# The first pair of an own tile's recurrence, moved into the down-projection of the tile before

## What was changed

The own tiles' pair 0 of the recurrence is worked before the tile begins. For the second to fourth own tile it is done within the second half of the down-projection of the tile before; for the first own tile it stands among its `z` chunks. Every later pair comes one round earlier, so round 3 has none. The two 128-channel groups of pair 0 are held in the space of `h_tok`. The transposes of the next norm move from the second half's first block to the first half's last. The weights `lx` 0 are loaded once more for each of the three boundaries.

```diff
@@ buffers
-    def xcf(ch):
+    def xcf(ti, ch):
+        if ti >= F0 and ch < 2:
+            return h_tok[ch][:, :].bitcast(F32)
         return gen[:, 8 + 2 * ((ch // 2) % 2) + ch % 2, :]
@@ TensorE, own_tile
-            lx_pair(ti, 0, lw, 3)
+            lx_pair(ti, 0 if ti == F0 else 1, lw, 3)
...
+            if ti == F0:
+                ri(ti, 0)
+                ri(ti, 1)
+                lx_pair(ti, 1, lw, 3)
...
-            ri(ti, 0)
-            ri(ti, 1)
+            ri(ti, 2)
+            ri(ti, 3)
             y_diag(ti, 0)
             for r in range(3):
                 state_in(ti, r)
-                if r == 1:
+                if r == 0:
                     lk, lw = weights(ti, "lx", 1)
-                lx_pair(ti, r + 1, lw, 0)
+                if r < 2:
+                    lx_pair(ti, r + 2, lw, 0)
...
-                ri(ti, 2 * r + 2)
-                ri(ti, 2 * r + 3)
+                if r < 2:
+                    ri(ti, 2 * r + 4)
+                    ri(ti, 2 * r + 5)
@@ TensorE, down-projection
-                        if h == 1 and ti + 1 < NT:
-                            if kb == 0:
-                                norm_T(1, ti + 1, i, i)
-                            if kb == 1 and i == 3:
-                                dt_in(ti + 1, 0)
-                            if kb == 2 and i == 2:
-                                decays(ti + 1, 1)
+                        if ti + 1 == NT:
+                            continue
+                        if (h, kb) == (0, 2):
+                            norm_T(1, ti + 1, i, 4 + i)
+                        if (h, kb, i) == (1, 0, 0):
+                            dt_in(ti + 1, 1)
+                        if (h, kb, i) == (1, 0, 1):
+                            lk, lw = weights(ti, "lx", 0)
+                            lx_pair(ti + 1, 0, lw, 1)
+                        if (h, kb, i) == (1, 1, 0):
+                            decays(ti + 1, 0)
+                        if (h, kb) == (1, 1) and i > 1:
+                            ri(ti + 1, i - 2)
@@ ScalarE, own_tile: rounds
-            lru_gates(ti, 0)
+            lru_gates(ti, 1)
             for r in range(4):
-                lru_exps(ti, r)
                 if r < 3:
-                    lx_in(ti, r + 1)
-                lru_roots(ti, r)
+                    lru_exps(ti, r + 1)
+                    if r < 2:
+                        lx_in(ti, r + 2)
+                    lru_roots(ti, r + 1)
@@ ScalarE, down-projection (after the first half's squares)
                 if h == 0 and ti + 1 < NT:
                     dt_out(ti + 1)
+                    lx_in(ti + 1, 0)
                     decays_out(ti + 1)
+                    lx_cast(ti + 1, 0)
+                    lru_gates(ti + 1, 0)
+                    lru_exps(ti + 1, 0)
+                    lru_roots(ti + 1, 0)
@@ VectorE, own_tile
-            lx_conv(ti, 0)
+            lx_conv(ti, 0 if ti == F0 else 1)
+            if ti == F0:
+                lru_ix(ti, 0)
+                lx_conv(ti, 1)
+                lru_b(ti, 0)
+                lru_scan(ti, 0)
...
+            lru_y(ti, 0)
             for r in range(4):
-                lru_ix(ti, r)
+                if r < 3:
+                    lru_ix(ti, r + 1)
                 state(ti, r)
                 y_sum(ti, r)
                 if r < 3:
-                    lx_conv(ti, r + 1)
+                    if r < 2:
+                        lx_conv(ti, r + 2)
                     mask(ti, r + 1)
-                lru_b(ti, r)
-                lru_scan(ti, r)
+                    lru_b(ti, r + 1)
+                    lru_scan(ti, r + 1)
                 y_norm(ti, r)
                 if r < 3:
...
-                lru_y(ti, r)
+                    lru_y(ti, r + 1)
@@ VectorE, down-projection
             if ti + 1 < NT:
                 norm_h(1, ti + 1, 0)
                 norm_h(1, ti + 1, 1)
+                for j in range(NJ):
+                    norm_out(ti + 1, j)
+                    if j < 2:
+                        norm_h(1, ti + 1, j + 2)
             for j in DOWN_J:
                 dve.wait_ge(*on("dn_q", ti, 0, j))
                 TT(dw0[j], bank[j], rowb[:, R_PN2:R_PN2 + 512], ALU.mult)...
             if ti + 1 < NT:
-                for j in range(NJ):
-                    norm_out(ti + 1, j)
-                    if j < 2:
-                        norm_h(1, ti + 1, j + 2)
                 dt_bias(ti + 1)
                 dt_a(ti + 1)
+                lx_conv(ti + 1, 0)
                 decays(ti + 1)
+                lru_ix(ti + 1, 0)
+                lru_b(ti + 1, 0)
+                lru_scan(ti + 1, 0)
             for i, j in enumerate(DOWN_J):
                 dve.wait_ge(*on("dn_q", ti, 1, j))
```

More of the change, by code:

```diff
@@ L314, in xb_gens @@
             return "xb_fn", ti, XB_PAIRS[i - 4][1]
-        return ("lx_sc", ti - 1, 7) if ti == F0 else ("nm_h", 1, ti, 3)
+        if ti == F0:
+            return "lx_sc", ti - 1, 7
+        return "lx_sc", ti, 1
     def lx_gens(ti, p):
+        if ti >= F0:
+            if p == 0:
+                return "nm_t", 1, ti, 3
+            if p == 3:
+                return "lx_hc", ti, 3
+            return ("lx_hc", ti - 1, 7) if ti == F0 else ("out", ti - 1, DOWN_J[-1])
         if p >= 2:
@@ L322, in lx_gens @@
             return ("bd",)
-        return ("lx_hc", ti - 1, 2 * p + 5) if ti <= F0 else ("out", ti - 1, DOWN_J[-1])
+        return "lx_hc", ti - 1, 2 * p + 5
     def segments(ti):
@@ L727, in own_tile @@
             z_chunk(ti, 1, 1, k, w, 5)
+            if ti == F0:
+                ri(ti, 0)
+                ri(ti, 1)
+                lx_pair(ti, 1, lw, 3)
+            tally.same(("w_free", lk), ("lx", ti, 2))
             xs_T(ti, 0, 2)
@@ L747, in own_tile @@
                 state_in(ti, r)
-                if r == 1:
+                if r == 0:
                     lk, lw = weights(ti, "lx", 1)
-                lx_pair(ti, r + 1, lw, 0)
-                tally.same(("w_free", lk), ("lx", ti, 2 * r + 2))
+                if r < 2:
+                    lx_pair(ti, r + 2, lw, 0)
+                    tally.same(("w_free", lk), ("lx", ti, 2 * r + 4))
                 if r == 1:
@@ L848, in own_tile @@
                         mm.then_inc(*up("p_ffn", "dn", ti, h, kb, j))
-                        if h == 1 and ti + 1 < NT:
-                            if kb == 0:
-                                norm_T(1, ti + 1, i, i)
-                            if kb == 1 and i == 3:
-                                dt_in(ti + 1, 0)
-                            if kb == 2 and i == 2:
-                                decays(ti + 1, 1)
+                        if ti + 1 == NT:
[7 more added lines that the diff above has]
+                            lx_pair(ti + 1, 0, lw, 1)
+                            tally.same(("w_free", lk), ("lx", ti + 1, 0))
+                        if (h, kb, i) == (1, 1, 0):
+                            decays(ti + 1, 0)
+                        if (h, kb) == (1, 1) and i > 1:
+                            ri(ti + 1, i - 2)
                     tally.same(("w_free", k), ("dn", ti, h, kb, j))
@@ L967, in lx_in @@
             act.wait_ge(*on(*lx_gens(ti, p)))
-            if p >= 2 and MODES[ti] == "F":
-                act.wait_ge(*on("lx_yb", ti, 2 * p - 3))
+            if p == 3 and MODES[ti] == "F":
+                act.wait_ge(*on("lx_yb", ti, 3))
             for ch in (2 * p, 2 * p + 1):
-                ACT(xcf(ch), bank[b + ch % 2], AF.Identity, scale=cvec[:, O_CWL + ch * 4 + 3:O_CWL + ch * 4 + 4],
+                ACT(xcf(ti, ch), bank[b + ch % 2], AF.Identity, scale=cvec[:, O_CWL + ch * 4 + 3:O_CWL + ch * 4 + 4],
                     bias=cvec[:, O_CBL + ch:O_CBL + ch + 1])
@@ L979, in lx_cast @@
                     act.wait_ge(*on("ri", ti, ch - 2) if p > 0 else on("ri", ti - 1, ch + 6))
-                ACT(xcb[ch % 2][:], xcf(ch), AF.Copy).then_inc(*up("a_lru", "xcb", ti, ch))
+                ACT(xcb[ch % 2][:], xcf(ti, ch), AF.Copy).then_inc(*up("a_lru", "xcb", ti, ch))
         def lru_gate(ti, ch):
@@ L987, in lru_gate @@
                 act.wait_ge(*on("lx_b" if ti < F0 else "lx_sc", ti, ch - 2))
-            elif MODES[ti] == "F":
-                act.wait_ge(*on("xb_fn", ti, XB_LAST + 1))
+            if MODES[ti] == "F":
+                if p == 1 or (p, ti) == (0, F0):
+                    act.wait_ge(*on("xb_fn", ti, XB_LAST + 1))
+            elif p > 0:
+                pass
             elif ti > 0:
@@ L1204, in own_tile @@
             xb_out(ti, 5)
-            lx_in(ti, 0)
+            lx_in(ti, 0 if i_f == 0 else 1)
             z_out(ti, 0, 1)
             z_out(ti, 1, 1)
+            if i_f == 0:
+                lx_cast(ti, 0)
+                lru_gates(ti, 0)
+                lru_exps(ti, 0)
+                lx_in(ti, 1)
+                lru_roots(ti, 0)
             xs_out(ti, 0)
@@ L1214, in own_tile @@
             seg_exps(ti, 0)
-            lx_cast(ti, 0)
+            lx_cast(ti, 1)
```

(22 more changed lines are left out.)

## The program it belongs to

```python
h = rmsnorm(x, mix_pre_norm)
u_z, u_xbc, u_dt, u_ly, u_lx, u_g = split(h @ w_in)
y_a = ssd_mixer(u_z, u_xbc, u_dt, ...)          # conv4, chunked scan, gated norm
# recurrent block (RG-LRU), 1024 channels in 16 blocks of 64:
gate = gelu(u_ly)
xc = causal_dwconv(u_lx, conv_w, conv_b)        # 4 taps
r = sigmoid(xc @ wr + br); i = sigmoid(xc @ wi + bi)      # block diagonal
log_a = -8 * r * softplus(-lam)
a = exp(log_a); bx = sqrt(1 - exp(2 * log_a)) * i * xc
h_t = a_t * h_{t-1} + bx_t                      # along the sequence
y_b = h * gate
m = sigmoid(g_a) * (y_a @ P_a) + sigmoid(g_b) * (y_b @ P_b)
x = x + rmsnorm(m @ w_out)
f = geglu(causal_dwconv(rmsnorm(x) @ w_up)) @ w_down
x = x + rmsnorm(f)
```

## The kernel as it stood

| | |
|---|---|
| median of 3 runs | 1749.01 us (1748.31 to 1750.52) |
| profiled execution | 1751.21 us, span 1749.5 us |
| TensorE matmul busy | 1463.2 us, 84% |
| VectorE busy | 1300.8 us, 74% |
| ScalarE busy | 1111.4 us, 64% |
| mean granted clock of TensorE | 0.93 of full |
| one own tile, down-projection to down-projection | 320.5 us (1062.5 to 1383.0) |

### Its profile

One profiled execution on the slowest core, in us unless ns is written; L12 is line 12 of the kernel. 1 busy time (PEld: TensorE's weight loads), 2 busy tenths in 40 slices (PEclk: granted clock), 3 DMA queues, 4 the chain that ended last, 5 costly groups with the idle time before them and its releaser, 6 DMA issues.

```text
span 1749.5 us, 26979 instructions; the slowest of 8 cores (1743.6 to 1749.5 us)
## 1 busy us (share of the span) xinstructions
PE 1463.2 (84%) x8830; PEld 760.6 (43%) x8830; DVE 1300.8 (74%) x1998; ACT 1111.4 (64%) x2093; POOL 137.7 (8%) x230
## 2 busy tenths in 40 slices
PE   3665676664898989999889899998989998898997
PEld 1232333322444557744445544444454444445443
DVE  2777787866799468848995795789669668975892
ACT  2787887875599265526992653589366537963651
POOL 5031222111000100000010000000100000000000
PEclk9877687866999989999999999999999999999999
DMA  9999999999422524553225355532524651235342
GB/s 208 137 228 120 123 121 122 124 150 139 116 97 73 170 72 145 167 186 130 97 97 169 121 186 175 174 110 79 169 94 157 208 192 49 98 136 177 124 165 96
DMA packets 80525, 240.72 MB, mean 138 GB/s; under 512 B 5506, under 2 KB 51970, under 8 KB 60292
## 3 DMA queue, kind: packets, MB, share of 16 engines
q1 hardware_dynamic: 32548, 200.17, 34.4%
q0 software_dynamic: 47840, 38.83, 21.4%
HBM read 264.19 MB, written 47.19 MB: 178 GB/s over the span
## 4 chain that ended last, share of the span: by engine, by line
PE 52%; ACT 16%; issue 15%; DVE 13%; DMA 3%; POOL 1%; DVEq 0%; ACTq 0%; POOLq 0%; another core or an unknown queue 0%
PE ps_pair L362 17%; PE ps_pair L702 15%; PE ps_pair L846 8%; ACT s_gen L875 6%; DVE s_gen L1338 4%; PE ps_pair L446 3%; PE ps_pair L699 3%; DMA s_slot<-w_in 3%; ACT s_junk L875 2%; DVE s_gen L1335 2%; ACT L875 2%; DVE s_ybuf L1335 2%; DVE s_ssm_state L1335 2%; PE ps_pair L562 1%; ACT s_xcb L875 1%
## 5 line engine op out<-in xcount | busy, mean ns | idle before, releaser
L1338 DVE SCALAR_TENSOR_TENSOR s_gen<-ps_pair,s_cvec,s_gen 128x509 f32<-128x509 f32 (+2 forms) x720 | 486.3, 741 | 62.9 <-ACT s_edge L875 60.6
L362 PE MATMUL ps_pair<-s_hT,s_slot 128*128 128x512 bf16 (+1 forms) x1664 | 376.8, 384 | 18.5 <-ACT s_gen L875 9.1
L875 ACT ACTIVATE s_gen<-ps_pair,s_cvec 128x512 f32<-128x512 f32 x304 | 219.5, 774 | 151.4 <-PE ps_pair L702 73.0
L702 PE MATMUL ps_pair<-s_hT,s_slot 128*128 128x512 bf16 (+1 forms) x1296 | 258.3, 362 | 12.6 <-ACT s_hT L875 12.6
L362 PEld LDWEIGHTS ps_pair<-s_hT,s_slot 128*128 128x128 bf16 x1664 | 160.3, 99 | 220.6 <-issue 44.5
L702 PEld LDWEIGHTS ps_pair<-s_hT,s_slot 128*128 128x128 bf16 x1296 | 128.4, 100 | 140.1 <-issue 13.8
L846 PE MATMUL ps_pair<-s_slot,s_regA 128*128 128x512 bf16 x768 | 169.8, 379 | 5.5 <-DVE s_gen L1338 4.5
L362 PE MATMUL ps_pair<-s_regB,s_slot 128*128 128x512 bf16 (+2 forms) x576 | 130.8, 380 | 17.6 <-DVE s_ybuf L1338 13.4
L875 ACT ACTIVATE s_junk<-ps_pair 128x512 bf16<-128x512 f32 (+2 forms) x49 | 36.2, 739 | 170.4 <-PE ps_pair L562 89.9
L875 ACT ACT_TABLE_LOAD x91 | 116.8, 1283 | 37.3 <-DVE s_gen L1338 11.8
L875 ACT ACTIVATE s_gen<-s_gen,s_cst 128x512 f32<-128x512 f32 x192 | 136.2, 775 | 0.3
(11 more groups left out here) (199 smaller groups left out, 2050.0 us busy)
## 6 DMA issues: line engine op xcount, KB each, us to landing
s_slot<-wscr SPq DMA_DIRECT2D x150, 1024.0 KB, 7.0
s_x_tok<-x SPq DMA_DIRECT2D x36, 512.0 KB, 9.8
wscr<-w_up POOLq DMA_DIRECT2D x12, 1024.0 KB, 105.9
out<-s_x_tok SPq DMA_DIRECT2D x16, 512.0 KB, 4.1
wscr<-w_down POOLq DMA_DIRECT2D x6, 1024.0 KB, 112.5
s_gen<-x SPq DMA_DIRECT2D x12, 512.0 KB, 8.4
s_slot<-w_in POOLq DMA_DIRECT2D x4, 1024.0 KB, 40.5
wscr<-w_in POOLq DMA_DIRECT2D x4, 1024.0 KB, 65.6
```

What stands on the lines that cost most here:

```text
L362: mm = pe.do.matmul(out, w[:, kc, co:co + 128], act_T[:, kc, cs], start=(kc == 0), stop=(kc == 7))
L702: mm = pe.do.matmul(pair[pr][:, k, ts], w[:, kc, co:co + 128], hT[:, kc, ts], start=(kc == 0), stop=(kc == 7))
L875: return act.do.activation(out=out, in_=in_, func=func, **kw)
L1338: return dve.do.scalar_tensor_tensor(out=out, in0=a, scalar=s, in1=b, op0=op0, op1=op1)
```

## Forecast, written ahead of the run

VectorE and ScalarE were taken to pace the own tiles' rounds, TensorE the down-projection. A net loss of 4.5 us at each of three boundaries, plus 0 to 5 us in the first tile, led to 1763 us, range 1745 to 1775.

## On the chip

Change in run time: +1.9%.

The changed kernel takes 1779.24 us (median of 4 runs, 1778.14 to 1790.82) against 1749.01 us for the kernel before (median of 3, 1748.31 to 1750.52); the ratio is 1.0186, with a 95% interval of 1.0133 to 1.0239. That is about 30 us longer. Rows that name no core are of core 5 before the change and of core 4 for every other kernel.

A forecast was written before the change was run, and what follows sets the result against it.

The forecast's parts named there:

- the failing step: First own tile: pair 0 put into its own front, where VectorE is nearly full, costs another 0 to 5 us.
- the scan's end: End of the down-projection: scan ends near 1111.3 us on the old clock, so convolutions start about 9 us later.
- TensorE's inserted work: End of the down-projection, where TensorE is full: 16 matmuls and two gate pairs add about 4 us.
- 4.6 back: Rounds: about 4.3 us from round 2's convolution, 1.3 in round 3, less about 1 before round 0; gain about 4.6.
- the right sum: Three boundaries: convolutions about 9 us later, against a gain of about 4.6, a net loss of 4.5 us each.
- The rival: Down-projection: recurrence ends before second half; only TensorE's 4 us paid, 7 returned, 1740 us; faster by over 0.2% given 0.18.

## Review

### Why the prediction was right at the boundaries and wrong in the first tile

The forecast was 1763 us, with a range of 1745 to 1775; the kernel took 1779.24. The direction was right, the size was not. The main cause of the slowdown is that one pair of the recurrence, a chain that hops between engines, was put into the engines' in-order queues ahead of work that the rest of the tile waits for. At each of the three boundaries it delays the output of the down-projection's second half by 9.1 us, of which 4.7 on average remain (14.1 us in all); in the first own tile it delays the state update of round 0 by 17.4 us, of which 13.9 remain.

**What the failing step was.** The forecast gave the first own tile "another 0 to 5 us", because its pair goes into its own front where VectorE is nearly full; its sum of 1763 leaves this tile half a microsecond. It cost 13.9 us: the tile went from 281.45 to 295.32 us, and a kernel with the change in that tile alone took 1761.4 to 1764.0 us, against 1748.4 to 1752.0 for the kernel before on the same chip. Only this term carried the time out of the range: 1749.0 with the forecast's 13.5 for the boundaries and the measured 13.9 here makes 1776.4. No working stands behind the 0 to 5; it holds only if nearly all of the added work on VectorE comes back in the later rounds and nothing waits. Neither was so. Ahead of the rounds VectorE got 9.3 us of added work and stood 8.1 us in three waits, because the chain (convolution, cast, gates, tanh, exponentials, roots, products, scan) waits at each hop for the engine before and holds up the next pair behind it. Of these 17.4 us the rounds gave back 5.1, all in round 2, which lost its convolution; rounds 0 and 1 kept their length, the products and the scan that round 3 lost gave nothing, and from round 3 on another 1.6 us were lost, where TensorE waited 2.84 us for ScalarE and then worked at a granted clock of 0.50.

**How far the first tile's cost is explained.** With pair 0's exponentials, roots, products and scan left out in that tile, 4.2 of the 13.9 us came back; with the chain put behind other work of the front, 2.9. Neither part alone is the price. The lag with which VectorE goes through rounds 1 and 2 tells the tile's cost in all three kernels: 17.3 us of lag and 13.9 of cost in the changed kernel, 14.4 and 11.0 with the chain put later, 13.5 and 9.7 with it left out, so 3.4 to 3.8 us come back each time. With the chain left out the 13.5 us are in the main a wait of 8.4 us for pair 1's projection and the 4.2 us of the second convolution, which now both stand ahead of round 0. What is open is that wait: pair 1's projection shares PSUM banks with pair 0 and stands behind pair 0's gates in TensorE's order, and its 16 matmuls took 5.31 us with the clock partly at 0.50, against 3.64 at full clock. Projecting pair 1 into other banks, or ahead of the gates, was not tried.

**What was right at the boundaries.** The forecast put the scan's end at 1111.3 us on the old clock, and with it the start of the second half's output about 9 us later, at a net loss of 4.5 us for each of three boundaries, 13.5 in all. The output began at 1128.05, which is 1111.29 on the old clock: 9.09 us later. The three tiles lost 3.76, 6.27 and 4.07 us, 14.1 in all, and the kernel with the boundaries alone took 1764.2 us. TensorE's inserted work was put at 4 us; its down-projection ends 4.1 us later. Of the lag at the first convolution, 9.1 us in all three tiles, the forecast wanted 4.6 back: 4.3 for the convolution that the third round loses, less about 1 for the product with the gate branch moved ahead of round 0, and 1.3 behind the gates. 4.3, 3.0 and 4.9 us came back by the gates; behind them 1.0 more in the first of these tiles and next to nothing in the two others. The average of 4.4 is near the forecast, while single tiles are up to 1.8 us off; in the dearest one TensorE had two stretches at a granted clock of 0.50 that the kernel before did not have there.

**What the right sum hid.** The changed kernel also holds a gain that was not forecast. Moving the transposes of the next norm into the first half, and its dt product and decay sums to an earlier place in the second, without the recurrence, makes the kernel faster: 1737.81 us, a ratio of 0.9924 (0.9904 to 0.9943). Before the change ScalarE waited 4.60 us, late in the down-projection, for the decay sums from TensorE, and the squares of the second half's output stood behind that wait. With early sums the first square starts 4.2 us sooner. Against that better kernel the recurrence ahead costs more than the 4.7 us: some 10 us at each boundary on core 4 (325.40, 326.56, 325.05 against 315.44, 316.48, 315.08), and about 9 by the whole kernels' times (1764.2 us with the boundaries alone against 1737.8).

**What the 10 us are.** With TensorE's inserted matmuls, the convolution, the cast and the tanh kept, but exponentials, roots, products and scan left out at the boundaries, the tiles took 315.58, 316.94 and 317.39 us. So the chain that was left out is nearly the whole price, and TensorE's 4 us are about paid for by what the rounds give back. In the trace the reason is plain: ScalarE works from 1114.69 to 1124.80 on the recurrence while the first square of the second half stands behind it; VectorE in turn waits 5.24 us for the roots and runs two products and the scan before it touches that output at 1128.05. The output begins 54.46 us into the down-projection in the changed kernel (54.11 with the boundaries alone) and 45.50 with the chain left out, so this delay is some 9 us. The granted clock differs too, 0.97 to 0.98 over these tiles with the chain and 0.99 without; what that costs by itself no run separates, nor the part of ScalarE from that of VectorE.

**The rival.** The strongest way to a faster kernel was held to be that the recurrence ends before the second half does, which was to give 1740 us. It didn't end in time: the scan ended at 1128.1, and TensorE's second half at 1123.5. The runs show that the number was about that of a kernel without the chain: with exponentials, roots, products and scan left out at the boundaries, and the first tile as before, it took 1739 to 1741 us.

### What to carry to other kernels

Before work is moved ahead into a stretch with idle time, look at what stands behind it in the queue of *each* engine that it passes through: here the idle time of ScalarE and VectorE lay before an urgent output, and a chain that delayed that output by 9 us cost 9 to 10 us a tile, although neither engine was full. Take a change with two halves apart and time each: the small half (the next norm and its sums delivered earlier, so that a copy no longer blocks the queue) gained 0.76%, and the large half hid it. A chain that passes between three engines in a full stretch costs its waits as well as its work, and what is moved ahead need not come back later: of 17.4 us 3.5 came back here. Removing one of two parallel chains shows only the part by which it is the longer.

### What the runs showed of the hardware that was not expected

After TensorE's wait of 4.00 us for the cast in the first own tile its granted clock was 0.64 of full, a mean between its two levels of 2.4 and 1.2 GHz, and the 16 matmuls of pair 1's projection took 5.50 us; before the change pair 0's projection, as many matmuls of the same shape, took 3.64 us in that front at a granted clock of 1.00. The window over those matmuls in the kernel after (granted clock third from the end):

```profile
482.90:488.30 5.40, 5.40 (x18) 2.05 (x16) 1.39 (x2) 5.37 (x8) 0.00 (x0) 0.64 0.00 2
```

So the matmuls behind a short wait took 1.9 us longer. Over the whole first tile the mean granted clock fell from 0.98 to 0.95.

A switch of ScalarE's function table costs 1.31 us from the end of the exponentials (1121.21, worked out from 1118.28 and 2.93) to the next operation at 1122.52, and the load itself 1.28. The Trainium skill, page "ScalarE: Activation LUTs", section "What ACT_TABLE_LOAD costs", gives about 1283 ns for the load and about 1380 ns for a drain, 2.66 us in all for a switch; the trace agrees with the load, but shows no such drain beside it here, so the measured 1.31 us is what counts at this place.
